# Where a DeltaNet sample's state decays: one GpSimd multiplication of all eight states, or inside VectorE's update

## What was changed

GpSimd's multiplication of the eight states by their decays is taken out. VectorE, instead of one addition of 128x512 for each half, issues one scalar_tensor_tensor for each of its four states, (`ss[:, b]` times its decay column) plus its quarter of the bank. The first half stays at slot 19 of the scan, the second moves to slot 20, and the store of the states from slot 20 to slot 22.

```diff
-        scan_p = Steps(sem("scan_pool"), "vnm sse goz")
+        scan_p = Steps(sem("scan_pool"), "vnm goz")
...
             def scan(h):
-                ec = handed[h % 2][-1]
                 yield 12
...
-                yield 14
-                pool.wait_ge(*scan_t.after("oS", h))
-                pool.wait_ge(*prep_p.after("ec2", h))
-                pool.tensor_tensor(ss[:], ss[:], ec[:, NCH:].unsqueeze(2).to_broadcast([P, NB, P]), ALU.mult)\
-                    .then_inc(*scan_p.done("sse"))
                 yield 18
...
                 nc.scalar.activation(one(go_hi, h), gout[:], ACT.Copy).then_inc(*scan_a.done("hi"))
-                yield 20
+                yield 22
                 act.wait_ge(*scan_d.after("ss2", h))
...
-                for k, bank, at in ((0, bu, 19), (1, bw, 19)):
+                for k, bank, at in ((0, bu, 19), (1, bw, 20)):
                     yield at
-                    dve.wait_ge(*scan_p.after("sse", h))
                     dve.wait_ge(*scan_t.after(f"Ss{k + 1}", h))
-                    half = ss[:, 4 * k:4 * k + 4].rearrange("p b v -> p (b v)")
-                    d(f"ss{k + 1}", tt(half, half, bank, ALU.add))
+
+                    for b in range(4 * k, 4 * k + 4):
+                        last = stt(ss[:, b], ss[:, b], ec[:, NCH + b:NCH + b + 1], bank[:, b % 4 * P:(b % 4 + 1) * P], ALU.mult, ALU.add)
+                    d(f"ss{k + 1}", last)
```

## What the kernel has to compute

```python
def step(S, xs):
    qc, kc, uc, wc, qkc, Gc = xs
    v_new = uc - jnp.einsum('bhld,bhdv->bhlv', wc, S)
    o = (jnp.einsum('bhld,bhdv->bhlv', qc * jnp.exp(Gc)[..., None], S)
         + jnp.einsum('bhij,bhjv->bhiv', qkc, v_new))
    g_last = Gc[..., -1]
    S = (S * jnp.exp(g_last)[..., None, None]
         + jnp.einsum('bhld,bhlv->bhdv', kc * jnp.exp(g_last[..., None] - Gc)[..., None], v_new))
    return S, o
```

## Baseline

| what | value |
|---|---|
| median time, 3 executions | 1947.4 us |
| profiled execution, its time / span | 1946.71 us / 1944.8 us |
| PE busy | 1901.3 us, 98% |
| DVE busy | 1203.5 us, 62% |
| ACT busy | 931.6 us, 48% |
| POOL busy | 169.4 us, 9% |
| chain that ended last, by engine | PE 91%, DVE 4%, ACT 2%, issue 2% |
| 100 to 600 us of the span: PE / DVE / ACT / POOL busy | 490.49 / 312.46 / 243.86 / 57.36 us |
| GpSimd's multiplication of `S_sample` (L760) | 8 times, median 1902 ns |
| store of `S_sample`, first issue / issue to landing, median | 165.3 us / 5.8 us |
| load of `S_sample`, first issue | 117.5 us |

### Profiler output for the unedited kernel

The page is one execution under the profiler, slowest core; times in us unless marked ns, Lnnn a source line. Parts: engine busy times, 40 slices in busy tenths (PEclk is TensorE's granted clock), DMA queues, the critical chain, the costliest instruction groups (busy, mean ns, idle before and its releaser), DMA issues.

```text
span 1944.8 us, 39096 instructions
## 1 busy us (share of the span) xinstructions
PE 1901.3 (98%) x14356; PEld 1856.2 (95%) x14356; DVE 1203.5 (62%) x2486; ACT 931.6 (48%) x1859; POOL 169.4 (9%) x332
## 2 busy tenths in 40 slices
PE   9999999999999999999999999999999999999996
PEld 8899999999999999999999999999999999999996
DVE  5766666566645656656655667654567664466742
ACT  5555455545534444455544544443444443454553
POOL 3001111011100110100022000000000000000021
PEclk9999999999999999999999999999999999999998
DMA  8555445545556666655756566555666656556552
GB/s 223 147 136 148 130 131 158 138 133 147 135 154 171 182 167 179 173 160 161 206 152 182 154 162 165 159 163 160 175 164 163 168 157 174 158 151 174 156 155 70
DMA packets 572609, 308.20 MB, mean 158 GB/s; under 512 B 10532, under 2 KB 567740, under 8 KB 572492
## 3 DMA queue, kind: packets, MB, share of 16 engines
q1 hardware_dynamic: 531943, 281.50, 53.2%
q10 hardware_dynamic: 40548, 25.13, 4.5%
HBM read 293.58 MB, written 13.02 MB: 158 GB/s over the span
## 4 chain that ended last, share of the span: by engine, by line
PE 91%; DVE 4%; ACT 2%; issue 2%; ACTq 0%; DMA 0%; DVEq 0%; POOL 0%; POOLq 0%
PE products L1806 28%; PE products L1808 27%; PE products L1807 27%; PE mixer L1787 3%; PE mixer L1917 1%; PE mixer L1923 1%; ACT w_hi L578 1%; DVE x_xt L1492 1%; DVE w_lo L585 1%; PE products L1991 0%; PE products L1965 0%; PE mixer L1869 0%; ACT conv_out L932 0%; PE mixer L2021 0%; PE products L1792 0%
## 5 line engine op out<-in xcount | busy, mean ns | idle before, releaser
L585 DVE TENSOR_TENSOR w_lo<-w_raw,w_hi 128x512 fp32r<-128x512 f32 x1037 | 718.9, 708 | 645.7 <-ACT w_hi L578 642.9
L578 ACT ACTIVATE w_hi<-w_raw 128x512 fp32r<-128x512 f32 x1037 | 628.2, 626 | 601.9 <-PE products L1808 573.4
L1806 PE MATMUL products<-h_hi,w_hi 128*128 128x288 f32 x1536 | 476.5, 310 | 0.1
L1807 PE MATMUL products<-h_lo,w_hi 128*128 128x288 f32 x1536 | 453.1, 295 | 0.0
L1808 PE MATMUL products<-h_hi,w_lo 128*128 128x288 f32 x1536 | 452.5, 295 | 0.0
L1806 PE MATMUL products<-f_hi,w_hi 128*128 128x288 f32 x1408 | 416.9, 296 | 0.0
L1807 PE MATMUL products<-f_lo,w_hi 128*128 128x288 f32 x1408 | 415.4, 295 | 0.0
L1808 PE MATMUL products<-f_hi,w_lo 128*128 128x288 f32 x1408 | 414.5, 294 | 0.0
L1806 PEld LDWEIGHTS products<-h_hi,w_hi 128*128 128x128 f32 x1536 | 289.2, 188 | 14.5 <-issue 10.4
L1807 PEld LDWEIGHTS products<-h_lo,w_hi 128*128 128x128 f32 x1536 | 289.1, 188 | 0.5
L1808 PEld LDWEIGHTS products<-h_hi,w_lo 128*128 128x128 f32 x1536 | 288.9, 188 | 0.0
(11 more groups left out here) (463 smaller groups left out, 2237.1 us busy)
## 6 DMA issues: line engine op xcount, KB each, us to landing
w_raw<-in_w_in SPq DMA_DIRECT2D x95, 1024.0 KB, 6.0
w_raw<-in_w_up SPq DMA_DIRECT2D x88, 1024.0 KB, 5.8
w_raw<-in_w_down SPq DMA_DIRECT2D x32, 1024.0 KB, 5.8
w_raw<-in_w_out SPq DMA_DIRECT2D x16, 1024.0 KB, 6.8
w_raw<-in_w_down SPq DMA_DIRECT2D x16, 768.0 KB, 4.8
w_raw<-in_w_branch_a SPq DMA_DIRECT2D x8, 1024.0 KB, 5.3
w_raw<-in_w_branch_b SPq DMA_DIRECT2D x8, 1024.0 KB, 5.3
S_sample<-in_state_gdn_S ACTq DMA_DIRECT2D x8, 512.0 KB, 7.7
```

What stands on the lines that cost most here:

```text
L578: nc.scalar.activation(ring_slot(whi, whi2, n, ring), raw[:, s % slots, 4 * j:4 * j + 4], ACT.Copy).then_inc(hi_ready, 1)
L585: nc.vector.tensor_tensor(ring_slot(wlo, wlo2, n, ring), raw[:, s % slots, 4 * j:4 * j + 4], ring_slot(whi, whi2, n, ring).bitcast(F32), A ...
L1806: mm(out, w_hi, x_hi, start=start, stop=False)
L1807: mm(out, w_hi, x_lo, start=False, stop=False)
```

## Forecast, written ahead of the run

TensorE was taken as the bound, busy 490.5 of 500 us. GpSimd's end gives nothing and VectorE's 10.3 us fits its idle time, so about 0 us, with 0 to 1 us allowed: 1947.5 us, between 1945.6 and 1949.3 us.

## On the chip

Change in run time: -0.48%.

The kernel after takes 1937.66 us (median of 5 executions, 1936.63 to 1938.22) against 1947.0 us for the kernel before on the same chip: 9.3 us less, ratio 0.9952 with a 95% interval of 0.9937 to 0.9966. "About 0 us" was forecast, with a range that ended at 1945.6 us.

The account below looks back on a forecast made before the run.

Parts of the forecast that it names:

- TensorE's waits taken for a head's own chain: TensorE, 100 to 600 us: its few waits are short turns for a head's own chain, 0.6 to 0.7 us at most.
- GpSimd's end taken to give back nothing: GpSimd: 8 operations of 1.90 us go away; no TensorE operation waits for them, so nothing comes back directly.
- The price on VectorE: VectorE: eight 330 ns instructions replace two 679 ns additions, 1.28 us more a head, 10.3 us over 8, against idle time.
- Slot 20 and the store: Scan slots 20 and 22: low weights 0.9 us later, store some 5 us later, buffer still free; 0 to 1 us allowed.
- the low weights would catch up: VectorE after slot 20: made three slots ahead of TensorE, later gaps of 1.1 to 2.3 us absorb the 0.9 us delay.
- the strongest way to a loss: Slot 20 burst delays TensorE's next subtraction and low weights, 8 x 1.8 = 14 us, 1962 us; slower by over 0.2%: 0.05.

## Looking back

### Why the prediction was wrong

**The main cause.** Once a head, GpSimd multiplied the eight states by their decays (1.90 us). While it did, VectorE could not get through an instruction with two inputs in SBUF. The one it met was the start of the next head's inverse, the two `x_xt` subtractions (128x256, then 32x32), for which TensorE waits. In six of seven such meetings the first took 2.02 us instead of 0.43 us; in the seventh it had started 0.03 us before GpSimd, and the second took 1.88 us instead of 0.17 us. With the multiplication kept whole but started one step later, the kernel took 1940.3 us against 1946.9 us. Put back as a multiplication by ones into the kernel after, it took that kernel from 1937.7 us to 1944.3 us, with the 7 waits of TensorE (5.1 us) back. Both ways it is worth 6.6 us. With two multiplications in a row at that point the kernel took 1963.1 us. The Trainium skill's page "GPSIMD Engine Reference", section "Key points", says that GpSimd shares its SBUF interfaces with VectorE and contends with VectorE instructions that have two SBUF inputs. The trace agrees: beside the multiplication started later, an instruction with two SBUF inputs (`nt`) took 1.83 us, where it takes 0.41 us in the kernel before, while one that reads PSUM (`z`) kept its 0.45 us.

**TensorE's waits taken for a head's own chain.** This was the step that failed. The forecast had seen TensorE's wait for VectorE's `x_xt`, 5.1 us in 7 waits, and took it for the chain's natural length. It did not ask why a 128x256 subtraction with a mean of 1.6 us took four times what others of that shape take (0.41 to 0.43 us), nor what GpSimd did at that moment. Its "0.6 to 0.7 us at most" was also too narrow, as other waits of the same stretch reached 1.0 us.

**GpSimd's end taken to give back nothing, since TensorE waits for none of its operations.** The premise is true and the conclusion false. No TensorE instruction waited for this multiplication, but it held up VectorE, for which TensorE did wait. The term set at 0 us measured 6.6 us.

**The price on VectorE.** The forecast was 330 ns for each of the 64 new instructions, and 339 ns were measured. But it added them up, 1.32 us for four, where four together took 1.11 us, since each starts before the record of the one in front ends. The update grew by 2 x 1.11 - 1.27 = 0.95 us a head and not by 1.28 us. That it would stay off the path was nearly right: with the multiplication on GpSimd and the same places, the kernel took 1944.3 us with either form of the update, and the profile's seven head periods differ by 0.6 us.

**Slot 20 and the store.** The forecast allowed a small loss, up to 1 us, for the longer VectorE burst. The new places gained instead, since half of the update no longer stands in front of the subtraction that TensorE needs next: with them alone the kernel took 1944.3 us, 2.6 us less (95% interval 0.8 to 4.5 us), of which the profile locates 1.6 us. TensorE's weight loads waited 2.2 us for that subtraction in place of 4.0 us; in the kernel after, where four fused instructions stand in front of it, they wait 2.8 us. That the low weights would catch up before TensorE saw the delay was right: its loads wait 0.8 us for them in 3 waits from 60 to 720 us, before and after. The later store made no wait for the next head's states that the trace shows.

**The sum.** By the medians, 6.6 us for the blocking and 2.6 us for the places are 9.2 us; 9.3 us were measured. Each of these differences has an interval of 2 to 3 us to either side, so that the terms meet this closely is luck. By the seven head periods of the profiles the blocking is worth 6.5 us and the places, with the fused update, 1.0 us, together the 7.5 us between the kernels before and after. The 14 us of the strongest way to a loss did not come.

### What to carry to other kernels

An instruction that takes several times what its shape takes elsewhere is a finding, even if it is short and VectorE is idle for over a third of the time: look at what GpSimd runs at that moment. A GpSimd instruction that nobody waits for can still be on the path when it overlaps a VectorE instruction with two SBUF inputs for which somebody waits. It then needs no removal: another start, 5 us later and beside work that nobody waits for, gave 6.6 of the 9.3 us here. Order within VectorE counts in the same way: put what TensorE needs next in front of the bulk.

### What was unexpected of the hardware

- The start decided who was held. In the six meetings where GpSimd was first, VectorE was held; in the one meeting where VectorE's 128x256 instruction started 0.03 us before GpSimd's multiplication, it kept its 0.43 us and the multiplication took 2.16 us instead of 1.90 us.
- The hold goes instruction by instruction. With two GpSimd multiplications that began at 343.03 and 345.00 us, the first `x_xt` instruction (128x256, from 343.19 us) got through after 2.02 us, as with one multiplication, and the next one, of 32x32 elements, was then held in its turn, 1.88 us for 0.17 us of work. The second multiplication took 1.96 us, the first 1.90 us.
- A VectorE instruction that is held counts as busy in the profile: 13.0 us for 8 instructions that need 3.4 us. A busy share of VectorE does not tell work from being held up.
- A longer wait of TensorE can cost its clock as well. With two multiplications in a row TensorE waited 2.4 us in six meetings, and behind two of them the granted clock fell from 1.00 to 0.50 (2.4 to 1.2 GHz) for some 3.3 us while TensorE was busy. No such fall shows from 80 to 600 us in the kernels before and after; the longest of these waits was 0.7 us before, and after there were none. The four executions of that kernel spread with the mean granted clock: 1960.2 and 1960.4 us at 0.994 and 0.995, 1965.8 us at 0.992, 1968.8 us at 0.990. Why the clock fell behind some of the waits and not behind others stays open.
